# Two softmax attention stages rearranged: where the head loops begin, where queries are turned, and how the output projections are ordered

### Which function is being tuned?

```python
# latent attention (16 heads; q and k 64 + 32 wide, v 64 wide)
q = (rms_norm(c_q, q_norm) @ w_uq).reshape(b, s, MLA_HEADS, MLA_NOPE_DIM + MLA_ROPE_DIM)
kv = (rms_norm(c_kv, kv_norm) @ w_ukv).reshape(b, s, MLA_HEADS, MLA_NOPE_DIM + MLA_V_DIM)
scores = (einsum(qn, k_nope) + einsum(qr, k_rope)) * scale     # k_rope: one for all heads
p = jax.nn.softmax(jnp.where(mask, scores, -jnp.inf), axis=-1)
m = merge_blocks(einsum('bhqk,bkhd->bqhd', p, v)) @ w_out
...
# banded attention with sinks (16 query heads, 4 key/value heads, 64 wide, window 128)
q = partial_rope((x @ w_q + b_q).reshape(B, S, A_Q_HEADS, A_HEAD_DIM), pos)
m = jnp.maximum(jnp.max(scores, axis=-1), sink)
e = jnp.exp(scores - m[..., None])
probs = e / (jnp.sum(e, axis=-1) + jnp.exp(sink - m))[..., None]
out = einsum(probs, vb) @ w_o + b_o
```

### What does the change do?

In both softmax stages the last dense tile is issued between the first two scores and the loop. In the latent stage the last value tile stands there, the values are copied in two parts, and the shared rotated key is copied to all heads by a DMA instead of GpSimd. In the banded stage the queries are made, rotated and turned in two halves of eight heads; the second half is turned inside the loop behind heads 4 and 5. The first half of the mixed rows is turned in the loop, and the output projection takes its weights by halves of their rows, so that its first units need the first eight heads alone. Splits of the output weights move into and behind the loop.

```diff
+        MIXED_AT = {"mla": 0, "mlstm": 2 * T, "swa": 3 * T}
+        def mix_bank(name, b):
+            return wk[:, b, :] if name == "mlstm" else acc[:, b, 0:BANK] if b < 2 else wk[:, b - 2, :]
...
+            def by_rows(U, w):
+                w = quarter_units(w)
+                for h in range(2):
+                    for c in range(2):
+                        load(U + 2 * h + c, w[h, c], 4, BANK)
...
+                pool.wait_ge(mla_s["c_kept"], 8)
+                pool.dma_start(mla_kT[NOPE:MLA_W, 1:HEADS, :],
+                               mla_kT[NOPE:MLA_W, 0:1, :].broadcast_to([ROPE, HEADS - 1, S])).then_inc(mla_s["k_copied"], 16)
                 pool.wait_ge(mla_s["fill_a"], 1)
                 pool.wait_ge(mla_s["rows_kept_v"], 1)
                 rope(nc.gpsimd, order, mla_q[:, :, :, NOPE:MLA_W], sin1, cos1, ROPE // 2, 3072, [0]).then_inc(mla_s["roped"], 1)
-                pool.wait_ge(mla_s["roped"], 1)
-                pool.wait_ge(mla_s["c_kept"], 8)
-                for h, end in MLA_COPIES:
-                    nc.gpsimd.tensor_copy(mla_kT[NOPE:MLA_W, h:end, :],
-                                          mla_kT[NOPE:MLA_W, 0:1, :].broadcast_to([ROPE, end - h, S]),
-                                          ).then_inc(mla_s["k_copied"], 1)
...
-                pool.wait_ge(swa_s["rows_kept_v"], 2)
-                rope(nc.gpsimd, order, swa_q[:, :, :, 0:ROPE2], sin2, cos2, ROPE2 // 2, 8192, [0]).then_inc(swa_s["roped"], 1)
+                pool.wait_ge(swa_s["rows_kept_v"], 3)
+                rope(nc.gpsimd, order, swa_q[:, :, 8:HEADS, 0:ROPE2], sin2, cos2, ROPE2 // 2, 8192).then_inc(swa_s["roped"], 1)
...
+            def turn_half(name, c):
+                for t in range(T):
+                    pe.wait_ge(mixed, MIXED_AT[name] + T * c + t + 1)
+                    for k in range(4 * c, 4 * c + 4):
+                        at = (k % 2) * S + t * P
+                        mm = nc.tensor.transpose(mix_bank(name, k // 2)[:, at:at + P], xn[:, t, k * P:(k + 1) * P],
+                                                 ident[:, :])
+                        if t == T - 1 and k % 2:
+                            mm.then_inc(mix_turned, 1)
...
+            def out_product(U, name, o):
+                mix_fresh[0] = o
+                for c in range(2):
+                    wait_unit(U + c)
+                    for t in range(T):
+                        mm = row_tile(U + c, acc[:, t, c * BANK:(c + 1) * BANK], 0, t, BANK)
+                    mm.then_inc(unit_done, 1)
+                    if c == 0:
+                        turn_half(name, 1)
+                for t in range(T):
+                    for c in range(2):
+                        if t == 0:
+                            wait_unit(U + 2 + c)
+                        mm = row_tile(U + 2 + c, acc[:, t, c * BANK:(c + 1) * BANK], 4, t, BANK)
+                        if t == T - 1:
+                            mm.then_inc(unit_done, 1)
+                    if t == 0:
+                        mm.then_inc(result, 1)
...
-            def attention(sm, qT, kT, v):
-
+            def attention(name, sm, qT, kT, v, between):
+                late = name == "swa"
+                def turn_late(i):
+                    if i == 0:
+                        pe.wait_ge(sm["roped"], 2)
+                    for b in range(2):
+                        if i:
+                            pe.wait_ge(sm["fill_v" if b else "fill_a"], 4)
+                        for e in range(2):
+                            for t in range(T):
+                                at = BANK + e * S + t * P
+                                mm = nc.tensor.transpose(acc[0:HD, b, at:at + P], swa_q[:, t, 8 + 4 * i + 2 * b + e, :],
+                                                         ident[:, :])
+                        mm.then_inc(sm["fill_ready"], 1)
                 def scores(h):
                     s = wk[:, h % 2, :]
                     if h >= 2:
                         pe.wait_ge(sm["max_ready"], h - 1)
-                    if sm is mla_s and h == MLA_COPIES[1][0]:
-                        pe.wait_ge(sm["k_copied"], 2)
+                    if late and h >= 8 and h % 2 == 0:
+                        pe.wait_ge(sm["fill_v" if h % 4 else "fill_a"], 4 + (h >= 12))
                     nc.tensor.matmul(s[:, 0:P], qT[:, h, 0:P], kT(h)[:, 0:P], start=True, stop=True)
                     nc.tensor.matmul(s[:, P:QB], qT[:, h, P:S], kT(h), start=True, stop=True).then_inc(sm["scores_ready"], 1)
@@ -812,6 +868,11 @@
                     pe.wait_ge(sm["probs_kept"], h + 1)
+                    if name == "mla" and h == 0:
+                        pe.wait_ge(sm["v_kept"], 2)
+                    if late and h == 8:
+                        pe.wait_ge(sm["fill_a"], 5)
+                        pe.wait_ge(sm["fill_v"], 5)
                     c = slice(h * HD, (h + 1) * HD)
                     p = probs_T[:, h % 2, :]
                     nc.tensor.matmul(acc[:, 0, c], p[:, 0:P], v(h, 0), start=True, stop=True)
@@ -820,12 +881,17 @@
                 scores(0)
                 scores(1)
+                between()
                 for h in range(HEADS):
                     if h + 2 < HEADS:
                         scores(h + 2)
                     turn_probs(h)
                     if h:
                         values(h - 1)
+                    if late and h in (4, 5):
+                        turn_late(h - 4)
+                    if h == HEADS - 3:
+                        turn_half(name, 0)
                 values(HEADS - 1)
...
                 pe.wait_ge(mla_s["rows_kept_v"], 2)
-                wh, wl = slot(whi, u, HEADS), slot(wlo, u, HEADS)
-                for t in range(T):
+                def v_tile(t):
+                    wh, wl = slot(whi, u, HEADS), slot(wlo, u, HEADS)
                     r = slice(t * P, (t + 1) * P)
                     for c in range(2):
                         h = slice(8 * c, 8 * c + 8)
                         mm = product(acc[:, t, c * BANK:(c + 1) * BANK], (xTh[:, 2, r], xTl[:, 2, r]),
                                      (wh[:, h, NOPE:P], wl[:, h, NOPE:P]), True, True)
-                mm.then_inc(unit_done, 1)
+                    return mm
+                v_tile(0).then_inc(mla_s["v_first"], 1)
                 pe.wait_ge(mla_s["roped"], 1)
                 pe.wait_ge(mla_s["roped_v"], 1)
                 turn_heads(mla_s, 10, mla_q, HEADS, MLA_W, 2)
                 pe.wait_ge(mla_s["fill_a"], 9)
                 pe.wait_ge(mla_s["fill_v"], 9)
-                pe.wait_ge(mla_s["k_copied"], 1)
-                pe.wait_ge(mla_s["v_kept"], 1)
-                attention(mla_s, mla_qT, lambda h: mla_kT[:, h, :], lambda h, t: mla_v[:, t, h * HD:(h + 1) * HD])
+                pe.wait_ge(mla_s["k_copied"], 16)
+                def between():
+                    v_tile(1).then_inc(unit_done, 1)
+                attention("mla", mla_s, mla_qT, lambda h: mla_kT[:, h, :], lambda h, t: mla_v[:, t, h * HD:(h + 1) * HD], between)
...
-                row_product(U + 4, lambda t, c: acc[:, t, BANK:D], halves=1)
+                def second_half(h, t):
+                    return row_tile(U + 4 + h, acc[:, t, BANK:D], 4 * h, t, BANK)
                 k = swa_kv[:, :, 0:KV_HEADS * HD].rearrange("p t (h w) -> p t h w", w=HD)
+                wait_unit(U + 4)
+                second_half(0, 0)
                 pe.wait_ge(swa_s["roped"], 1)
                 turn_heads(swa_s, 0, k, KV_HEADS, HD, 2)
-                pe.wait_ge(swa_s["roped"], 2)
+                second_half(0, 1).then_inc(unit_done, 1)
                 pe.wait_ge(swa_s["roped_v"], 1)
-                turn_heads(swa_s, 2, swa_q, HEADS, HD, 2)
-                pe.wait_ge(swa_s["fill_a"], 5)
-                pe.wait_ge(swa_s["fill_v"], 5)
+                turn_heads(swa_s, 2, swa_q, 8, HD, 2)
+                wait_unit(U + 5)
+                second_half(1, 0)
+                pe.wait_ge(swa_s["fill_a"], 3)
+                pe.wait_ge(swa_s["fill_v"], 3)
+                def between():
+                    second_half(1, 1).then_inc(unit_done, 1)
                 group = HEADS // KV_HEADS
-                attention(swa_s, swa_qT, lambda h: swa_kT[:, h // group, :],
-                          lambda h, t: swa_kv[:, t, (KV_HEADS + h // group) * HD:(KV_HEADS + h // group + 1) * HD])
+                attention("swa", swa_s, swa_qT, lambda h: swa_kT[:, h // group, :],
+                          lambda h, t: swa_kv[:, t, (KV_HEADS + h // group) * HD:(KV_HEADS + h // group + 1) * HD], between)
...
+                if name in ("mla", "swa"):
+                    out_product(U + STAGE_UNITS[name] - 4, name, outs)
+                    outs += 1
...
+                    if sink and h in (5, 6):
+                        act.wait_ge(sm["fill_ready"], 2 * h - 3)
+                        A(swa_qT[:, 4 * h - 12:4 * h - 10, :], acc[0:HD, 0, BANK:D].rearrange("p (e s) -> p e s", e=2),
```

(103 more changed lines are left out.)

5 lines of the change are left out of this document (2 added, 3 removed).

### Where does the old version spend its time?

How to read it: one execution, slowest core, us unless ns; L and a number is a source line. 1 busy time by engine, 2 the same in 40 slices (tenths; PEclk the granted TensorE clock), 3 DMA queues, 4 the chain that set the end, 5 groups by cost and what they waited for, 6 DMA issues and landing times.

```text
span 1792.4 us, 24274 instructions
## 1 busy us (share of the span) xinstructions
PE 1704.9 (95%) x10586; PEld 1538.4 (86%) x10586; DVE 964.4 (54%) x1035; ACT 777.7 (43%) x943; POOL 47.2 (3%) x114
## 2 busy tenths in 40 slices
PE   7999998999999999979999999978999989889998
PEld 6999897799999999868899987968998767789996
DVE  5544554455445544573654454575555654655556
ACT  5434534454335434544544444234444434344442
POOL 1000000000000000020000001000000010000000
PEclk9999998999999999985999999999999985799999
DMA  6655463046554655330366555336555440266652
GB/s 225 200 192 188 137 209 121 25 152 212 188 181 140 213 191 187 126 118 1 132 210 193 182 165 171 123 104 214 188 188 194 147 164 1 94 194 187 188 195 76
DMA packets 187720, 283.07 MB, mean 158 GB/s; under 512 B 5672, under 2 KB 142495, under 8 KB 187487
## 3 DMA queue, kind: packets, MB, share of 16 engines
q1 hardware_dynamic: 184702, 271.29, 46.1%
q0 software_dynamic: 2912, 10.24, 1.8%
HBM read 280.46 MB, written 1.05 MB: 157 GB/s over the span
## 4 chain that ended last, share of the span: by engine, by line
PE 84%; DVE 8%; DMA 4%; ACT 3%; issue 1%; SPq 0%; POOL 0%; DVEq 0%; ACTq 0%
PE wk L545 13%; PE wk L547 13%; PE wk L546 13%; PE acc L545 12%; PE acc L546 12%; PE acc L547 11%; DVE weights_low L1405 3%; ACT weights_high L1080 2%; PE wk L800 1%; PE wk L807 1%; PE wk L799 1%; DMA weights_raw<-ffn_w_in_dram 1%; DMA weights_raw<-mlp_w_up_dram 1%; DMA weights_raw<-mlp_w_down_dram 1%; PE acc L819 1%
## 5 line engine op out<-in xcount | busy, mean ns | idle before, releaser
L1405 DVE TENSOR_TENSOR weights_low<-weights_raw,weights_high 128x2048 fp32r<-128x2048 f32 (+1 forms) x258 | 588.0, 2283 | 564.4 <-ACT weights_high L1080 564.3
L1080 ACT ACTIVATE weights_high<-weights_raw 128x2048 fp32r<-128x2048 f32 (+1 forms) x258 | 489.4, 1900 | 261.1 <-PE acc L547 77.6
L545 PE MATMUL wk<-turned_high,weights_high 128*128 128x256 f32 x1936 | 548.9, 284 | 0.6 <-DVE weights_low L1405 0.6
L546 PE MATMUL wk<-turned_low,weights_high 128*128 128x256 f32 x1936 | 548.5, 283 | 0.0
L547 PE MATMUL wk<-turned_high,weights_low 128*128 128x256 f32 x1936 | 548.5, 283 | 0.0
L545 PEld LDWEIGHTS wk<-turned_high,weights_high 128*128 128x128 f32 x1936 | 372.0, 192 | 3.8 <-issue 1.3
L546 PEld LDWEIGHTS wk<-turned_low,weights_high 128*128 128x128 f32 x1936 | 372.1, 192 | 2.5
L547 PEld LDWEIGHTS wk<-turned_high,weights_low 128*128 128x128 f32 x1936 | 372.1, 192 | 0.0
L545 PE MATMUL acc<-weights_high,hidden_high 128*128 128x512 f32 x616 | 243.4, 395 | 12.2 <-DVE hidden_low L1526 12.2
L546 PE MATMUL acc<-weights_low,hidden_high 128*128 128x512 f32 x616 | 242.6, 394 | 0.0
L547 PE MATMUL acc<-weights_high,hidden_low 128*128 128x512 f32 x616 | 241.8, 393 | 0.0
(11 more groups left out here) (268 smaller groups left out, 1235.3 us busy)
## 6 DMA issues: line engine op xcount, KB each, us to landing
weights_raw<-ffn_w_in_dram SPq DMA_DIRECT2D x88, 1024.0 KB, 5.1
weights_raw<-ffn_w_out_dram SPq DMA_DIRECT2D x44, 1024.0 KB, 4.9
weights_raw<-mlp_w_up_dram SPq DMA_DIRECT2D x32, 1024.0 KB, 5.6
weights_raw<-mlp_w_down_dram SPq DMA_DIRECT2D x32, 1024.0 KB, 5.0
weights_raw<-sb_w_in_dram SPq DMA_DIRECT2D x12, 1024.0 KB, 5.1
weights_raw<-a_w_in_dram SPq DMA_DIRECT2D x12, 1024.0 KB, 5.2
weights_raw<-ple_w_gate_dram SPq DMA_DIRECT2D x8, 1024.0 KB, 5.0
weights_raw<-sb_w_out_dram SPq DMA_DIRECT2D x4, 1024.0 KB, 5.1
```

The source lines that it names most:

```text
L545: nc.tensor.matmul(dst, lh, rh, start=first, stop=False)
L546: nc.tensor.matmul(dst, lh, rl, start=False, stop=False)
L1080: A(part(whi, u), part(raw, u), ACT.Copy).then_inc(high_ready, 1)
L1405: V.tensor_tensor(part(wlo, u), part(raw, u), part(whi, u).bitcast(F32), ALU.subtract).then_inc(unit_ready, 1)
```

### How long did it take before?

| | before |
|---|---|
| median of three runs | 1791.92 us |
| the profiled execution's own time | 1794.11 us |
| its span | 1792.4 us |
| TensorE matmul busy | 1704.9 us (95%) |
| VectorE busy | 964.4 us (54%) |
| ScalarE busy | 777.7 us (43%) |
| DMA, mean | 158 GB/s |
| mean granted TensorE clock | 0.946 |
| chain that ended last | TensorE 84%, VectorE 8%, DMA 4%, ScalarE 3% |

### What happened to the run time?

New time over old: 0.9713, so faster.

The kernel after took 1731.65 us (median of 4 executions, 1730.8 to 1733.7). The kernel before took 1781.68 us beside it (median of 4, 1768.32 to 1792.81); the ratio is 0.9713 with a 95% interval of 0.9645 to 0.9781. So 1781.68 us is a median that no execution took; against the faster group the change gains 36 to 41 us, against the slower one 60 to 62 us. The profiled one (1794.11 us) is of the slower group. All executions of after lie within 3 us.

The account below looks back on a forecast made before the run. TensorE was taken to bound the kernel, full at half clock in both softmax loops. Savings of about 8, 2 and 8 us around them made about 18 us; with a third for full clock, 1770 us was predicted, range 1738 to 1785.

Parts of the forecast that it names:

- the case taken for the likeliest: Both softmax head loops stay at half clock and only work around them is saved; a time within 2% had 0.68.
- The forecast's sum of 18 us: About 8 us ahead of the latent loop, 2 behind it, 8 around the banded loop, both loops at half clock.
- one loop or more at full clock: Latent and banded head loops: one or both start and even stay at full clock, about 17 us a loop; chance a third.
- the clock of the loops: Both softmax loops: TensorE full at granted clock 0.50; the latent one, 3.2 us a head, cannot shrink unless the clock rises.
- the forecast's condition for full clock: At the loops' entry: without the wait ahead, a loop may start and stay at full clock, as the stick-breaking one does.
- the 20 us: Whole kernel before: one run already lies 20 us under the other two, noted beside the full-clock case.
- 2.1 us a head at full clock and 17 us a loop: Inside a head loop at full clock: some 2.1 us a head, bound by the softmax chain, gaining about 17 us a loop.
- Ahead of the latent loop 8 us: The 5.91 us wait goes, last transposes come in at full clock, the last fill is partly covered: about 8 us.
- around the banded one about 8 us net: Banded stage, waits and transposes ahead of and behind the loop, less 3.7 us of query transposes returning inside: about 8 us.
- Behind the loops 2 us: Latent stage, last value product to output projection: 16 transposes go half into the loop, half under projection tiles; about 2 us net.
- The forecast way to a slower kernel: Splits stall the loops and the clock stays low through the output projections: 1800 us; slower by over 2% had 0.02.

### Why was the prediction wrong?

**The direction was right, and the case taken for the likeliest was the wrong one.** The forecast's sum of 18 us was made with both head loops at half clock, and the forecast was 1770 us with a range of 1738 to 1785; a third was left for one loop or more at full clock. Measured were 1731.65 us, with both loops at full clock in the trace. The main cause of the outcome is TensorE's granted clock in the two loops: 0.50 in the profile before, 1.00 after. From the first scores to the first projection product the latent stage went from 56.7 to 33.1 us and the banded one from 61.6 to 39.4 us, 45.8 of the 63.2 us between the two profiled spans. That the clock gives this and not the moved work was shown by adding 54 products that nothing reads to the kernel before, in its idle times and at the entries of the loops: it fell to 1742.46 us, and the same stretches took 33.1 and 38.4 us.

**The step that failed is the clock of the loops, which the main sum put at no gain.** The profile had the loop at 0.50 with TensorE busy for 10.00 us of 10, and this was read as a property of the loop: full, and still not given more. It is not. With dense products only behind the first two scores, where the change puts its dense tile, the kernel before took 1753.09 us with both loops at full clock, though the latent loop's wait of 5.9 us ahead was still there and had lowered the clock. With products only in the waits ahead, it took 1765.81 us, and the banded loop fell to 0.50 behind a wait of 0.98 us at its bare entry. With the change in place and the dense tile moved ahead of the first scores, the time was 1742.82 us, and 1757.21 us in the execution whose trace shows the banded loop at 0.50. So beginning the loop under a dense piece is by these runs the part of the change that does most, and the forecast's condition for full clock, that the wait ahead goes, does not name it.

The entry is not all of it. With the change in place and two splits of VectorE and ScalarE put back ahead of the latent loop (1739.0 us), the banded loop was entered at full clock under its dense tile, lost the clock at its fifth head behind a wait of 0.63 us, and came back two heads later; its stretch took 3.2 us longer. What decides inside a loop stays open.

**Signs were at hand in the profile of before.** Its banded loop began at full clock: the first scores took 0.46 us for two matmuls, where the latent loop's took 0.77. It fell behind the loop's own first wait:

```profile
1476.61 0.80 PE L799 MATMUL wk<-work 64*128 64x128 f32 x2 [0.98 <-DVE attention_stat L1614]
```

So taking away the wait ahead could not be what brings this loop to full clock. The stick-breaking loop, which the forecast named as one that starts and stays at full clock, starts at half: granted clock 0.50 from 295 to 305 us, 1.00 from 310 us on. A loop can come up. And one of the three times of before was 1771.45 us beside 1792.81 and 1791.92, while a profile shows one execution. Among 24 executions of before, twelve lie at 1768 to 1773 us and twelve at 1791 to 1793. For 20 of them the mean granted clock is on record: 0.958 to 0.962 in the faster group, 0.947 to 0.950 in the slower, so the groups differ in the clock. In the kernel before with a burst of products at the fifth latent head, the latent loop had come to full clock by itself ahead of the burst and took 21.8 us less than in the profile of before, which is the distance of the groups. That the faster group is just this is inferred from that kernel, since no trace of before itself shows it. The forecast named the 20 us, and gave the case a third.

**The price of the clock was too low.** 2.1 us a head at full clock and 17 us a loop were forecast. A head takes 1.66 us in the latent loop and 1.94 us in the banded one (3.2 and 3.6 at half clock), and a loop with its tail gives 23 us. The softmax chain on VectorE and ScalarE was taken as the bound at full clock; in the kernel before with products in its idle times TensorE was still busy 10.00 of 10 us there. With the right size, the forecast's own case of both loops at full clock is 1792 - 18 - 46 = 1728 us, 4 us off. In part this is luck: outside the two stretches of the loops both stages together gave 13.9 us and not 18, and 3.5 us came from where the change does nothing.

**The work around the loops was sized nearly right, the cost behind them was too low.** Ahead of the latent loop 8 us were forecast and 9.4 came, of which 1.4 us is the tile that moved into the loop; around the banded one about 8 us net, where 12.4 us came ahead of it alone, 2.7 us of it the moved tile. Behind the loops 2 us were forecast as a gain in the latent stage; instead the two stretches behind them became 7.8 us longer. 1.6 us of this are transposes that moved there, as forecast, and 1.6 us the first latent projection products, which ran at half clock. The rest is mainly TensorE waiting for the rows of the next stage, 2.96 us instead of 0.54 behind the latent projection and 6.82 instead of 4.51 behind the banded one. For the banded one these are the waits of VectorE and ScalarE in the kernel after (who waited for what, total us, times, longest), and the same wait in the kernel before:

```profile
DVE weights_low L1502 <- ACT weights_high L1166: 6.4, 2, 5.4
...
ACT weights_high L1166 <- DMA weights_raw<-mlp_w_up_dram: 6.2, 2, 5.7
...
DVE weights_low L1405 <- ACT weights_high L1080: 7.7, 2, 5.5
```

The wait itself is not new. What moved is its place: the last split that stands ahead of the normalization in VectorE's program order begins 16.9 us behind the first projection product before (1552.66 us) and 19.4 us after (1489.87 us), and these 2.4 us are the whole loss of that stretch. It waits for a unit of weights that lands 15.0 us behind that product before (1550.7 us) and 17.4 us after (1487.9 us). A load needs a free raw buffer, and in the changed order the splits that free them come later; that this is why it lands late is read from the code and was not tested.

Beyond the clock, the rearrangement is worth about 1742.46 - 1731.65 = 10.8 us against the kernel before with its idle times filled; part of this is the time of the added products themselves.

**The forecast way to a slower kernel did not come.** The longest waits of TensorE for the maxima inside the loops, where the splits now stand, were 0.5 and 0.6 us. The low clock did reach the projection behind the latent loop, but only for its first products (0.66 from 817 to 822 us, 1.00 behind them), and not throughout.

Of the Trainium skill, the page "TensorE: Matmul & The Clock Gate", section "What's actually happening", says that the clock is gated by recent activity: "the default state is throttled, and activity releases the throttle". The fall in the latent wait of 5.91 us and the return under six dense products behind it agree. By that rule alone, though, a loop that shows 10.00 of 10 us busy should be released as well, and the profile before has it at 0.50 for some 50 us; the busy column does not show what the gate counts. The page's section "HAM oscillation — how this bites in real kernels" warns of waits between bursts of matmuls; here, in four traces, the whole banded loop ran at half clock behind a single wait of 0.98 us at its entry.

### What carries over to other kernels?

When a stretch with small matmuls is at half clock in the profile, ask what TensorE did at its entry before taking the clock as given: a handful of products that nothing reads, put there, tells whether real dense work moved to that place will pay. In these runs the dense piece did more behind the first instructions of the loop, where it covers the loop's first latency, than ahead of them (1731.65 against 1742.82 us). And where the times of a kernel fall into two groups, find out which one the profile shows before any sum is made from it.

### What was not expected of the hardware?

- A loop in which TensorE is busy all the time can have either clock. The heads of the banded loop ran at 0.50 for over 50 us in one kernel and at 1.00 in another, 3.6 or 1.94 us a head.
- The clock fell behind a wait of 0.98 us. In four traces (the kernel before; the same with a burst in the latent loop; the same with filled waits ahead of the loops; the changed kernel with its dense tile ahead of the first scores) the banded loop was entered at full clock, had this wait behind its first two scores, and was at 0.50 from its first heads to its last.
- A wait's length alone did not decide it. At the latent loop's bare entry, with a wait of 0.72 us, the clock was kept in two traces and lost in a third, where it was back at the second head. In the changed kernel with two splits put back, the banded loop lost it behind a wait of 0.63 us.
- In the kernel before with products only behind the first scores, the clock was at the lower level in the wait ahead and in six dense products (3.12 us) at the latent entry, and at the upper one from the next scores on.
- The return also happens without dense work: in the stick-breaking loop in both kernels, in the latent loop in the case above, and in the banded loop with the two splits put back. What decides it there stays open.
